# Key panels of the first attention placed between the row panels of the opening, in parts of two k-tiles, with folded sums of squares

## What was changed

The stream of panels is reordered: four row panels, the first key panel, two row panels, the second key panel, the last two row panels. The key products are issued in parts (`key_part`: one panel, some k-tiles, one column half) between the row products and turns, and the last parts stand around glr and the first gate products. The two key panels keep four panel banks open, so the row products 4 to 7 go to work banks. The squares of each input are folded on VectorE from eight tiles to one, and the sum of latent tokens and that of context tokens become two products with two factors (`norm_factor` counts one more from there on). ScalarE and VectorE issue the scaling, the splits of h1 and those of the weight halves in an order that matches. Left out below are the table of layer positions, the counts that rise by one in later stages, and a few unchanged or moved calls of `lower_half`.

```diff
@@ -40,7 +40,8 @@
-LAYERS = [("mod_first", "R", 8), ("gla_k", "S", 2), ("gla_q", "S", 2), ("gla_r", "S", 4),
+LAYERS = [("rows_a", "R", 4), ("gla_k0", "S", 1), ("rows_b", "R", 2), ("gla_k1", "S", 1), ("rows_c", "R", 2),
+          ("gla_q", "S", 2), ("gla_r", "S", 4),
           ("gla_v", "SAA", 4), ("mods", "A", 4), ("gla_out", "S", 4), ("ffn_in", "SSA", 11),
           ("ffn_out", "SSA", 5), ("ffn_out_rest", "S", 1), ("qkv", "S", 12), ("z", "S", 4),
           ("band_q", "SA", 4), ("band_k", "S", 4), ("band_v", "S", 4), ("gates", "S", 8),
...
@@ -161,6 +162,11 @@
         gl_tok = mod_flat[:, 0:48].rearrange("p (a b c) -> p a b c", a=3, b=2)
         w_ba = sb("w_beta_a", [P, KT, 16])
         hrow = sb("head_rows", [40, 2])[32:40]
+
+        TURNED = (1, 2, 0, 2)
+
+        def row_bank(a):
+            return PB[:, a, 0:256] if a < 4 else MB[:, a - 4, 0:256]
         def col(name, i=0, n=1):
             return cols[:, COL[name] + i:COL[name] + i + n]
@@ -442,13 +448,17 @@
             def row_product(a):
-                if a >= TURNS:
-                    pe.wait_ge(S("rows_read"), a - TURNS + 1)
+                if a == 4:
+                    pe.wait_ge(S("norm_factor"), 1)
+                elif a in (5, 6):
+                    pe.wait_ge(S("mods_read"), a - 4)
+                elif a == 7:
+                    pe.wait_ge(S("norm_factor"), 2)
                 for h in range(2):
                     u = 2 * place[("R", a)] + h
                     pe.wait_ge(S(f"landed{u % RAW}"), 16 * (u // RAW + 1))
                     for g in range(4):
-                        pe.matmul(PB[32 * g:32 * g + 32, a % TURNS, 0:256], cpad[:, 4 * h + g, :],
+                        pe.matmul(row_bank(a)[32 * g:32 * g + 32], cpad[:, 4 * h + g, :],
                                   raw[:, u % RAW, g * 256:g * 256 + 256], start=(h == 0), stop=(h == 1))\
                             .then_inc(S(f"rows{g}"), 1)
@@ -457,36 +467,62 @@
                 for a in (2 * q, 2 * q + 1):
                     pe.wait_ge(S("rows_read"), a + 1)
                     for m in range(2):
-                        o = MB[:, (q + 1) % 4, 4 * (a % 2) + 2 * m:4 * (a % 2) + 2 * m + 2]
+                        o = MB[:, TURNED[q], 4 * (a % 2) + 2 * m:4 * (a % 2) + 2 * m + 2]
                         rows = slice(m * P, m * P + P)
                         ins = pe.matmul(o, mod_rows[:, a, rows], group_sum, start=True, stop=True)
                 ins.then_inc(S("rows_turned"), 1)
             pe.wait_ge(S("c_ready"), 1)
+            pair = lambda k: 2 * k
+            keys = [[0, 1], [2, 3]]
+
+            def key_part(j, tiles, m, completes=False):
+
+                if tiles[0] in (0, 4):
+                    open_half(j, tiles[0] // 4)
+                for k in tiles:
+                    pe.wait_ge(S("h1_lo"), k + 1)
+                    w0 = k % 4 * 256 + m * P
+                    ins = three_pass(PB[:, keys[j][m], :], tuple(w[:, w0:w0 + P] for w in parts_of(j, k)),
+                                     tuple(v[:, 2 * k:2 * k + 2, :] for v in (hhi, hlo)),
+                                     start=(k == 0), stop=(k == KT - 1))
+                if completes:
+                    ins.then_inc(S("multiplied"), 1)
+
+            def norm_row(t, b):
+                pe.wait_ge(S("squares_folded"), t + 1)
+                pe.matmul(MB[:, b, 0:T], ones[:, 0:P], sq1[:, 0, t * T:t * T + T], start=True, stop=True)\
+                    .then_inc(S("norm_sum"), 1)
+
             row_product(0)
+            norm_row(0, 0)
             row_product(1)
             pe.wait_ge(S("group_sum"), 1)
             turn_rows(0)
             row_product(2)
             row_product(3)
-            pe.wait_ge(S("squares_folded"), 2)
-            for k in range(4):
-                ins = pe.matmul(MB[:, 0, :], ones[:, 0:P], sq1[:, k, :], start=(k == 0), stop=(k == 3))
-            ins.then_inc(S("norm_sum"), 1)
             turn_rows(1)
+            norm_row(1, 3)
             row_product(4)
+            turn[0] += 4
+            key_part(0, [0, 1], 0)
+            key_part(0, [0, 1], 1)
             row_product(5)
+            key_part(0, [2, 3], 0)
             turn_rows(2)
+            key_part(0, [2, 3], 1, True)
+            key_part(1, [0, 1, 2, 3], 0)
             row_product(6)
+            key_part(1, [0, 1, 2, 3], 1)
             row_product(7)
-            pe.wait_ge(S("norm_factor"), 1)
+            key_part(0, [4, 5], 0)
             turn_rows(3)
-
-            pair = lambda k: 2 * k
-            j = 0
-            panel(j, pair, 2, "h1_lo")
-            j += 1
+            key_part(0, [4, 5], 1)
+            key_part(1, [4, 5], 0)
+            key_part(1, [4, 5], 1)
+            key_part(0, [6, 7], 0)
+            key_part(0, [6, 7], 1, True)
             pe.wait_ge(S("wgl_landed"), 16)
             pe.wait_ge(S("mods_read"), 4)
             for k in range(KT):
@@ -505,19 +541,22 @@
                         if i == 3:
                             ins.then_inc(S("gate_sum"), 1)
+            key_part(1, [6, 7], 0, True)
             pe.wait_ge(S("gate_w_landed"), 128)
             pe.wait_ge(S("glr_ready"), 1)
             gate_products(0)
-            b = [take_turn() for _ in range(2)]
+            key_part(1, [6, 7], 1, True)
+            j = 2
+            b = [take_turn()]
             for h in range(2):
                 open_half(j, h)
                 for m in range(2):
-                    quarter(j, h, m, b, pair, 2)
+                    quarter(j, h, m, b, pair)
                 if h == 0:
                     pe.wait_ge(S("gate_biased"), 4)
                     gate_products(1)
             j += 1
-            for _ in range(6):
+            for _ in range(5):
                 panel(j, pair)
                 j += 1
             def ctx_scores():
...
@@ -974,15 +1013,16 @@
             def read_rows(a):
                 for g in range(4):
                     act.wait_ge(S(f"rows{g}"), 2 * a + 2)
-                act.activation(mod_rows[:, a, :], PB[:, a % TURNS, 0:256], ACT.Copy).then_inc(S("rows_read"), 1)
+                act.activation(mod_rows[:, a, :], row_bank(a), ACT.Copy).then_inc(S("rows_read"), 1)
             def h1_upper(q):
-                for k in (2 * q, 2 * q + 1):
-                    for s in range(2):
-                        act.wait_ge(S("h1_scaled"), 2 * k + s + 1)
+                for s in range(2):
+                    for k in (2 * q, 2 * q + 1):
+                        act.wait_ge(S("h1_scaled"), 2 * q + 2 * s + k + 1)
                         o = h1[:, k, s * T:s * T + T]
                         ins = act.activation(o, o, ACT.Identity, bias=modc[:, k, s:s + 1])
-                    ins.then_inc(S("h1_ready"), 1)
+                        if s:
+                            ins.then_inc(S("h1_ready"), 1)
                 for k in (2 * q, 2 * q + 1):
                     act.wait_ge(S("h1_ready"), k + 1)
                     act.activation(hhi[:, 2 * k:2 * k + 2, :].rearrange("p a b -> p (a b)"), h1[:, k, :], ACT.Copy)\
@@ -994,24 +1034,28 @@
             for k in (0, 4):
                 act.activation(sq1[:, k:k + 4, T:2 * T], xc[:, k:k + 4], ACT.Square).then_inc(S("input_squares"), 1)
             read_rows(1)
+            act.wait_ge(S("norm_sum"), 1)
+            factor(rs[:, 0:T], MB[:, 0, 0:T], D, 0, "norm_factor")
             read_rows(2)
             read_rows(3)
-            act.wait_ge(S("norm_sum"), 1)
-            factor(rs[:], MB[:, 0, :], D, 0, "norm_factor")
+            upper_half(0)
+            act.wait_ge(S("norm_sum"), 2)
+            factor(rs[:, T:2 * T], MB[:, 3, 0:T], D, 0, "norm_factor")
             h1_upper(0)
             read_rows(4)
+            upper_half(1)
+            h1_upper(1)
             read_rows(5)
-            h1_upper(1)
+            upper_half(2)
+            h1_upper(2)
             read_rows(6)
+            upper_half(3)
             read_rows(7)
-            h1_upper(2)
-            upper_half(0)
             h1_upper(3)
             act.dma_start(cwide[:], bass.AP(c_rows.tensor, 0, [[0, P], [1, D]])).then_inc(S("c_landed"), 16)
             act.dma_start(w_ba[:], w_beta_a).then_inc(S("small_landed"), 16)
             act.dma_start(hrow, head_rows).then_inc(S("small_landed"), 16)
-            upper_half(1)
-            upper_parts(1)
+            upper_half(4)
             turn = 0
             def bank():
@@ -1026,16 +1070,20 @@
                 for m in range(2):
                     act.activation(g_k[:, 2 * i + m, :], bank(), ACT.Copy).then_inc(S("panel_evacuated"), 1)
-            product(0)
+            act.wait_ge(S("multiplied"), 2)
             evacuate_keys(0)
-            upper_parts(2)
+            upper_half(5)
+            act.wait_ge(S("multiplied"), 4)
+            evacuate_keys(1)
+            upper_half(7)
+            upper_half(8)
             def soft(d):
                 x4, e4 = (v[:, 4 * d:4 * d + 4, :] for v in (g_x, g_soft))
```

(109 more changed lines are left out.)

## What the kernel has to compute

```python
mods = silu(c) @ mod_w + mod_b              # shift, scale, ... for x; the same with c_ctx for the context
def rms_norm(x, g):
    return x * lax.rsqrt(jnp.mean(x * x, axis=-1, keepdims=True) + EPS) * g
def modulate(h, shift, scale):
    return h * (1.0 + scale) + shift
h_lat = modulate(rms_norm(x, g), shift, scale)
h_ctx = modulate(rms_norm(ctx, g), shift_c, scale_c)
# gla_mixer, for h_lat and h_ctx (256 tokens each):
z = h @ w_in
q, k, v, r, glr = jnp.split(z, ...)         # k: 512 columns, q: 512, v: 1024, r: 1024, glr: 32
g = jax.nn.log_sigmoid(jnp.einsum('blzr,zrk->blzk', glr, w_gate) + b_gate) / GLA_GATE_NORM
# chunked scans with cumsum(g), exp(b), exp(-b), over both directions, then norm, gate by r, w_out
```

## Baseline

| what | value |
| --- | --- |
| time, median of three runs | 1036.68 us (1034.71 to 1036.95) |
| profiled execution: time, span | 1037.48 us, 1035.7 us |
| TensorE matmul busy | 955.3 us (92%) |
| VectorE busy, ScalarE busy | 702.7 us (68%), 547.3 us (53%) |
| mean granted clock of TensorE | 0.972 |
| chain that ended last | PE 76%, DVE 13%, ACT 5%, DMA 2%, issue 2% |

### Profiler output for the unedited kernel

The page is one execution under the profiler, slowest core; times in us unless marked ns, Lnnn a source line. Parts: engine busy times, 40 slices in busy tenths (PEclk is TensorE's granted clock), DMA queues, the critical chain, the costliest instruction groups (busy, mean ns, idle before and its releaser), DMA issues.

```text
span 1035.7 us, 19911 instructions
## 1 busy us (share of the span) xinstructions
PE 955.3 (92%) x8438; PEld 903.5 (87%) x8438; DVE 702.7 (68%) x1112; ACT 547.3 (53%) x829; POOL 27.0 (3%) x71
## 2 busy tenths in 40 slices
PE   4699999969999999799899999989998699999995
PEld 1489999869999999699699998978998499999994
DVE  2659937677777665888774543566568778888744
ACT  2658232654544435756736334466764466766434
POOL 2100000000000000400100000000000000000000
PEclk9899999989999999899999999999999799999997
DMA  9834656548888887257424336543457545656921
GB/s 333 283 102 148 246 197 211 196 131 272 278 271 277 286 274 265 82 182 250 130 91 145 124 129 147 184 144 122 140 188 248 177 130 178 196 185 199 326 91 41
DMA packets 57400, 196.78 MB, mean 190 GB/s; under 512 B 6096, under 2 KB 10592, under 8 KB 57056
## 3 DMA queue, kind: packets, MB, share of 16 engines
q1 hardware_dynamic: 51840, 187.72, 54.2%
q10 hardware_dynamic: 5216, 7.53, 2.8%
q0 software_dynamic: 256, 0.26, 0.1%
HBM read 194.43 MB, written 1.06 MB: 189 GB/s over the span
## 4 chain that ended last, share of the span: by engine, by line
PE 76%; DVE 13%; ACT 5%; DMA 2%; issue 2%; ACTq 0%; SPq 0%; DVEq 0%
PE panel_banks L399 65%; DVE w_lo L1460 3%; DVE mix_work L1802 3%; DMA raw<-in_panels 2%; PE work_banks L768 2%; ACT w_hi L946 2%; DVE raw L1493 1%; PE work_banks L596 1%; PE work_banks L697 1%; PE work_banks L739 1%; PE work_banks L556 1%; PE work_banks L529 1%; PE work_banks L851 1%; PE work_banks L796 1%; ACT gla_work L984 0%
## 5 line engine op out<-in xcount | busy, mean ns | idle before, releaser
L399 PE MATMUL panel_banks<-act_hi,w_hi 128*128 128x256 f32 (+1 forms) x1600 | 462.0, 289 | 25.9 <-DVE w_lo L1460 10.1
L399 PE MATMUL panel_banks<-act_lo,w_hi 128*128 128x256 f32 (+1 forms) x1600 | 454.0, 284 | 0.0
L399 PE MATMUL panel_banks<-act_hi,w_lo 128*128 128x256 f32 (+1 forms) x1600 | 453.5, 283 | 0.0
L1460 DVE TENSOR_TENSOR w_lo<-raw,w_hi 128x1024 fp32r<-128x1024 f32 x260 | 315.5, 1222 | 141.6 <-ACT w_hi L946 140.9
L946 ACT ACTIVATE w_hi<-raw 128x1024 fp32r<-128x1024 f32 x260 | 272.3, 1055 | 164.0 <-PE panel_banks L399 121.7
L399 PEld LDWEIGHTS panel_banks<-act_hi,w_hi 128*128 128x128 f32 x1600 | 303.8, 190 | 38.5 <-issue 20.7
L399 PEld LDWEIGHTS panel_banks<-act_lo,w_hi 128*128 128x128 f32 x1600 | 304.4, 190 | 1.9 <-issue 0.5
L399 PEld LDWEIGHTS panel_banks<-act_hi,w_lo 128*128 128x128 f32 x1600 | 303.9, 190 | 1.6
L399 PE MATMUL panel_banks<-hidden_hi,w_hi 128*128 128x256 f32 x352 | 98.6, 280 | 2.4 <-ACT hidden_hi L1165 2.4
L399 PE MATMUL panel_banks<-hidden_hi,w_lo 128*128 128x256 f32 x352 | 98.4, 279 | 0.0
L399 PE MATMUL panel_banks<-hidden_lo,w_hi 128*128 128x256 f32 x352 | 98.2, 279 | 0.0
(11 more groups left out here) (268 smaller groups left out, 974.7 us busy)
## 6 DMA issues: line engine op xcount, KB each, us to landing
raw<-in_panels SPq DMA_DIRECT2D x356, 512.0 KB, 5.1
mix_work<-delta_rows ACTq DMA_DIRECT2D x2, 1024.0 KB, 11.9
x_t<-in_x ACTq DMA_DIRECT2D x1, 1024.0 KB, 9.4
gla_work<-in_ctx_x ACTq DMA_DIRECT2D x1, 1024.0 KB, 14.5
mix_work<-in_rel_bias ACTq DMA_DIRECT2D x1, 1024.0 KB, 10.2
out_x<-ffn_work SPq DMA_DIRECT2D x4, 256.0 KB, 2.5
mix_work<-in_rel_bias ACTq DMA_DIRECT2D x1, 768.0 KB, 14.9
c_wide<-in_c_rows ACTq DMA_DIRECT2D x1, 512.0 KB, 4.0
```

Of the source, the lines that this page charges most:

```text
L399: ins = pe.matmul(out_, a, b, start=start and p == 0, stop=stop and p == 2, skip_group_check=True)
L1460: dve.tensor_tensor(wlo[:, v_ % PARTS, :], raw[:, u % RAW, :], whi[:, v_ % PARTS, :].bitcast(F32), ALU.subtract)\
```

## On the chip

New time over old: 1.0046, so close to no change.

The kernel became slower: 1042.06 us, median of 20 runs (1036.67 to 1047.3), against 1037.17 us of 20 runs of the kernel before on the same chip (1034.46 to 1040.36, but for one run of 3290.57); ratio 1.0046, 95% interval 1.0032 to 1.0061. The profiled execution took 1038.89 us, one of the shorter ones. In its page the busy times hardly differ from those of before; of the chain that ended last PE has one point less, DVE and DMA have one point more each.

A forecast was written before the change was run, and what follows sets the result against it. VectorE's chain from the gates to the first value panel was taken to bound the gain: a start perhaps 4 us earlier and three fewer 1.22 us splits, about 8 us together, giving 1028.5 us, range 1022 to 1034.5.

The forecast's parts named there:

- the sum of squares: Opening, TensorE: folding eight squared tiles to one cuts the sum from 4.76 us to two products, about 1.2 us.
- the 3 us counted: Opening: the shorter sum of squares takes some 3 us off the path to the normalisation.
- key products fit into TensorE's waits: Opening: some 22 us of key work moves into TensorE's waits; with half clock and sums, at most some 16 us gained.
- VectorE's chain: Gates to first value panel: its delivery about 8 us earlier, not TensorE's 16 us, should reach the end.
- The start: Gates on VectorE: the chain starts perhaps 4 us earlier than 73.21 us, after ScalarE's key evacuations and four half splits.
- The three splits: VectorE's chain from the gates to the value panel: three fewer splits of 1.22 us within it.
- The last tile of h1: Opening: delayed row panels bring the last act_lo tile at about 49 instead of 46.6 us.
- strongest way to lose: Opening: row turns, key products and transfers wait in turn; last act_lo tile 56 us, about 1040 us; slower overall 0.09.
- the old wait of the opening: First key panel: TensorE waits 7.2 us for weights, then starts at half clock, costing about 2.3 us.

## Afterwards

### Why the prediction was wrong

The prediction was 1028.5 us, faster by 8 us. The kernel took 1042.06 us, 4.9 us more than before.

**The main cause.** TensorE did gain time in the opening, but it stood still later for weights that were not split, because ScalarE and VectorE work through their queues in order and the splits of the last r panels and of the first value panel stood behind work on the gates, which started no earlier. TensorE waited 11.3 us for such splits, 8.22 us of it for the first half of the value panel, and restarted at a granted clock of 0.50. With only the splits of the value panel and the evacuation of two r panels moved ahead in the queues, and the gates left as they were, the kernel took 1032.43 us, 0.9953 of the kernel before and about 9.6 us under the changed kernel.

**What held.** The forecast that the sum of squares would shrink from 4.76 us to about 1.2 us was right in kind: the two products of the changed kernel took 1.22 and 0.68 us, 1.90 us together. The folding alone, put into the kernel before, gave a ratio of 0.9982, about 1.9 us, not the 3 us counted. The forecast that key products fit into TensorE's waits was right too: the query products started at 62.33 us instead of 74.81 us, 1.3 us of it being the second gate products that moved behind them. And it was foreseen that VectorE's chain, not TensorE, would set what reaches the end.

**The step that failed.** VectorE's unbroken chain, from the gates to the lower part of the value panel's second half, was to carry the gain to the end: "the chain of VectorE starts perhaps 4 us earlier than 73.21; with three fewer splits of 1.22 us within it, it delivers about 8 us earlier." It started at 73.32 us, before at 73.21 us, and delivered the second half of the value panel at 114.27 us, before at 112.83 us: 41.0 us for the chain, before 39.6 us. Both terms were wrong:

- The start. ScalarE takes the gates up when it comes to them in its queue. It waited 4.14 us for the end of the second key panel, evacuated it (1.1 us) and split three halves (3.0 us), and began at 66.38 us, before at 65.34 us. The prediction had named this order and still put the start 4 us earlier. The order explains 2.6 us: the gates' input was ready at 63.78 us. It doesn't explain the whole of the 4 us, for the input itself came only 1.5 us earlier than before (65.31 us), since TensorE now issues most of the second key panel ahead of the first gate products (59.73 us, before 61.29 us). This is read from the traces. With the last row products pulled ahead, the last tile of h1 came 2.6 us earlier, but the gate products and the second key panel came no earlier, the gates started at 74.63 us and the time was 1042.96 us. Gates put ahead of the second key panel, on ScalarE or on TensorE, were not tried.
- The three splits. They are fewer (seven instead of ten from the gates up to the second half of the value panel, 3 x 1.14 us), but they had filled times in which VectorE otherwise waits for ScalarE: now it stands still for 0.5 us, 2.6 us and 1.5 us, 4.6 us together, between 73 and 104 us, where it had no such wait before. With the split behind the 2.6 us moved ahead on ScalarE, the context scores came 2.0 us earlier.

**The last tile of h1.** It came at 53.8 us, forecast 49, before 46.6 us. This was mis-sized, and it is near what the prediction's strongest way to lose supposed (the last tile at 56 us, the gates later, 1040 us). The time was near too, but the late tile is not enough as the cause: with it 2.6 us earlier nothing was won.

**What was left out.** A wait of TensorE has a second price. The prediction counted it for the old wait of the opening (about 2.3 us at half clock), but not for waits that the change could bring. After the 8.22 us the first value panel ran at the lower of the two clocks for part of its way (granted clock 0.50 from 109.8 to 113.0 us): from its first product to the context scores it took 13.2 us, before 11.3 us. Later start (1.1 us) and slower run (1.9 us) make the 3.0 us by which the context scores came late.

The Trainium skill says in "PSUM — Partial Sum Buffer", section "Engine vs sequencer instructions", that the queues of ScalarE and VectorE are strictly first in, first out. The trace agrees: ScalarE stood idle for 7.68 us before the second decays (its exponentials of the gates' running sums), at 99.92 us, with the split of the value panel's first half behind them until 106.85 us; moved ahead in the program, the same split ran at 94.96 us.

```profile
99.92 1.06 ACT L1092 ACTIVATE gla_work<-gla_work 128x1024 f32<-128x1024 f32 x1 [7.68 <-DVE g_ends L1653]
...
106.85 1.06 ACT L985 ACTIVATE w_hi<-raw 128x1024 fp32r<-128x1024 f32 x1
```

**What stays open.** The profiled execution was 3.1 us behind the one before at 664.9 us (band scores: 664.9 against 661.8 us) and 1.1 us at the end, while the medians are 4.9 us apart. Between single executions the granted clock differs in late stretches that the change doesn't touch (800 to 825 us: 0.92, before 0.86; 825 to 850 us: 0.80, before 0.86). What makes the 3.0 us of the opening 4.9 us in the median was not settled.

### What to carry to other kernels

Time won on one engine lasts only if the queues of the engines that feed it are brought forward with it: after such a change, look for the next point where the winner waits for the others, and ask which instruction stands ahead of the awaited one and whether it needs to. Work that is taken out of a queue may have been the filling of a wait; count the wait that it leaves before counting the gain (here 3.4 us of splits went and 4.6 us of waits came). When an operation of ScalarE or VectorE waits for another engine, what stands behind it in the queue waits too, here for 7.68 us; so splits of weights that the critical engine needs soon belong ahead of it. Here that move, with two evacuations, was worth 9.6 us.

### What was not expected of the hardware

After a wait of 8.22 us TensorE's products of 256 columns followed each other at 0.21 us (110.17, 110.38, 110.59 us) until 114.4 us, at full clock at 0.12 us (100.73, 100.84, 100.96 us). These are the rows of the timeline of the changed kernel:

```profile
110.17 0.41 PE L405 MATMUL panel_banks<-w_lo,act_hi 128*128 128x256 f32 x1
110.38 0.41 PE L405 MATMUL panel_banks<-w_hi,act_lo 128*128 128x256 f32 x1
```

```profile
100.73 0.28 PE L405 MATMUL panel_banks<-act_hi,w_hi 128*128 128x256 f32 x1
100.84 0.28 PE L405 MATMUL panel_banks<-act_lo,w_hi 128*128 128x256 f32 x1
```

So this wait in the middle of the kernel cost more than its length, 1.9 us more, about a quarter of the wait again. The length of a wait alone doesn't tell whether that happens: after the wait of 2.50 us at 91.72 us the products followed each other at 0.12 us (granted clock 1.00 from 91.6 to 94.0 us), but with the value splits moved ahead, a wait of 2.58 us was followed by products 0.21 us apart from 93.97 to 96.7 us. Runs of the changed kernel also spread more (1036.67 to 1047.3 us, 20 runs) than those with the value splits ahead (1031.71 to 1036.12 us, only 6 runs); why was not settled.
